# First products of the 64 late expert tiles made in the stage that builds the weights' table

**Profiler page.** How to read it: one execution, slowest core, us unless ns; L and a number is a source line. 1 busy time by engine, 2 the same in 40 slices (tenths; PEclk the granted TensorE clock), 3 DMA queues, 4 the chain that set the end, 5 groups by cost and what they waited for, 6 DMA issues and landing times. The chain is left out here.

```text
span 2315.7 us, 41345 instructions
## 1 busy us (share of the span) xinstructions
PE 2038.7 (88%) x16472; PEld 1808.0 (78%) x16472; DVE 1625.9 (70%) x2750; ACT 965.6 (42%) x1541; POOL 125.5 (5%) x109
## 2 busy tenths in 40 slices
PE   8977799988789987988788888999668999999996
PEld 4974699977568876877777778999556777999996
DVE  3758788766579876765565654899997776666665
ACT  2515443344643334332444534445563334444443
POOL 1000000000310004410001100000000000000000
PEclk9968999989889998996998889999999999999998
DMA  7571588644157853222000134776006666555553
GB/s 268 210 184 57 204 326 317 244 161 152 56 219 280 312 181 120 93 81 76 3 4 3 65 128 159 229 221 197 5 3 216 224 211 215 194 183 185 194 186 137
DMA packets 166825, 376.37 MB, mean 163 GB/s; under 512 B 12778, under 2 KB 111722, under 8 KB 155114
## 3 DMA queue, kind: packets, MB, share of 16 engines
q1 hardware_dynamic: 157426, 365.44, 45.9%
q10 hardware_dynamic: 9218, 8.40, 1.1%
HBM read 362.78 MB, written 11.01 MB: 161 GB/s over the span
## 5 line engine op out<-in xcount | busy, mean ns | idle before, releaser
L1366 ACT CAST experts_v_hi<-experts_v 128x1024 fp32r<-128x1024 f32 x128 | 134.3, 1049 | 219.0 <-DMA experts_v<-in_peer_v 112.4
L1392 DVE TENSOR_TENSOR experts_v_lo<-experts_v,experts_v_hi 128x1024 fp32r<-128x1024 f32 x128 | 156.8, 1225 | 95.0 <-ACT experts_v_hi L1366 94.1
L1340 PE MATMUL experts_py<-experts_v_hi,experts_c_hi 128*128 128x512 f32 x512 | 203.9, 398 | 18.8 <-DVE experts_v_lo L1392 17.9
L1576 PE MATMUL ffn_pa<-all_h_hi,ffn_u_hi 128*128 128x256 f32 x704 | 199.5, 283 | 7.8 <-DVE ffn_u_lo L1641 7.6
L1341 PE MATMUL experts_py<-experts_v_lo,experts_c_hi 128*128 128x512 f32 x512 | 201.3, 393 | 0.0
L1577 PE MATMUL ffn_pa<-all_h_lo,ffn_u_hi 128*128 128x256 f32 x704 | 198.1, 281 | 0.0
L1578 PE MATMUL ffn_pa<-all_h_hi,ffn_u_lo 128*128 128x256 f32 x704 | 198.1, 281 | 0.0
L1344 PE MATMUL experts_py<-experts_v_hi,experts_c_lo 128*128 128x512 f32 x512 | 158.6, 391 | 0.0
L3130 PE MATMUL route_pa<-all_h_hi,route_u_hi 128*128 128x256 f32 x512 | 146.6, 286 | 8.8 <-DVE route_u_lo L3015 8.8
L3131 PE MATMUL route_pa<-all_h_lo,route_u_hi 128*128 128x256 f32 x512 | 145.8, 285 | 0.0
L3132 PE MATMUL route_pa<-all_h_hi,route_u_lo 128*128 128x256 f32 x512 | 145.8, 285 | 0.0
(11 more groups left out here) (587 smaller groups left out, 5761.2 us busy)
## 6 DMA issues: line engine op xcount, KB each, us to landing
experts_v<-in_peer_v SPq DMA_DIRECT2D x128, 512.0 KB, 3.4
ffnw_u<-in_ffn_columns SPq DMA_DIRECT2D x44, 1024.0 KB, 7.8
ffn_ada_w<-in_ada_w SPq DMA_DIRECT2D x40, 1024.0 KB, 5.3
route_u<-in_peer_u SPq DMA_DIRECT2D x64, 512.0 KB, 3.8
experts_u<-in_peer_u SPq DMA_DIRECT2D x64, 512.0 KB, 4.4
ffnw_v<-in_ffn_rows SPq DMA_DIRECT2D x44, 512.0 KB, 8.7
l1w_w<-in_diff_w_in SPq DMA_DIRECT2D x12, 1024.0 KB, 5.1
main_mod<-in_dn_w_qkv SPq DMA_DIRECT2D x24, 512.0 KB, 3.3
```

The lines of the kernel that those rows point to most:

```text
L1340: pe.matmul(py[:, 2 * t + n, :], c_hi[:, b, part], v_hi[:, b, cols], start=start, stop=False)
L1392: dve.tensor_tensor(v_lo[:, i % 2, :], v[:, i % 2, :], v_hi[:, i % 2, :].bitcast(F32), ALU.subtract).then_inc(v_split, 1)
L1576: pe.matmul(out, u_hi[:, b, cols], h_hi[:, c, :], start=(c == 0), stop=False)
```

**Timings so far.**

| What | Value |
|---|---|
| measured time, median of three | 2320.12 us |
| span of the profiled execution | 2315.7 us |
| mean granted TensorE clock, share of full speed | 0.937 |
| TensorE busy with matmuls, over the span | 2038.7 us (88%) |
| VectorE busy, over the span | 1625.9 us (70%) |
| ScalarE busy, over the span | 965.6 us (42%) |
| table stage, first matmul to the end of its last copy | 1629.8 to 1734.65 us |
| first matmul of the expert stage | 1741.52 us |
| its early tiles, 1770 to 1830 us: matmuls, DMA share | 240, 0.66 |
| its late tiles, 2120 to 2180 us: matmuls, DMA share | 389, 0.52 |
| its last matmuls begin | 2297.37 us |

**Computes.**

```python
def _peer(x, w_q, sub_keys, u_tab, v_tab):
...
    gate = jax.nn.softmax(top_s, axis=-1)
...
        hid = jnp.einsum('td,thkd->thk', xb, u_tab[ib]).astype(jnp.float32)
        coef = (jax.nn.gelu(hid, approximate=False) * gb).astype(xb.dtype)
        return jnp.einsum('thk,thkd->td', coef, v_tab[ib])
```

**Patch.** The stage that builds the table also loads the 64 late tiles of `u`, splits them, makes their first products and gelus, and stores these in memory, one tile beside each group of four tokens. Its loops are unrolled, and the one-hot operands have two buffers in place of four. At its end it starts the loads of the first three tiles of `v` and of kept first products, into two rings that live through both stages (a `Feed` is such a ring: `begin` starts its first loads, `load` one more, `wait` waits for one). The expert stage takes 128 second products, all with kept first products; `v` and its split have three buffers in place of two, the weighted coefficients two in place of one, and their rounding is done by ScalarE in place of VectorE. Runs of three or more deleted lines are left out of the diff; they stand in the listing above.

```diff
-def experts(nc, k, name, columns, rows, h_split, early, hid_kept, kept, table, then):
+def experts(nc, k, name, feeds, kept, table, then):
+    feed_v, feed_h = feeds
+    n_tiles = len(feed_v.sources)
     ring = 3
     with Stage(nc, name) as st:
...
+        v_hi, v_lo = (st.sb(n, [P, ring, D], F32R) for n in ("v_hi", "v_lo"))
+        coef = st.sb("coef", [P, 2, S])
         c_hi, c_lo = (st.sb(n, [P, 2, S], F32R) for n in ("c_hi", "c_lo"))
-        pa = st.ps("pa", [P, 2, CW])
+        x = st.sb("x", [P, TT, D])
         py = st.ps("py", [P, TT * 2, CW])
...
+        gate, spare = feed_v.slot(n_tiles - 3), feed_v.slot(n_tiles - 2)
+        tmp = spare.rearrange("p (a n) -> p a n", a=2)
         block = st.block()
...
         @block.sync
         def _(sp):
             for i in range(n_tiles):
...
+                if i >= feed_h.ring:
+                    sp.wait_ge(weighed, i - feed_h.ring + 1)
+                    feed_h.load(sp, i)
+                if i >= feed_v.ring:
+                    sp.wait_ge(v_split, i - feed_v.ring + 1)
+                    feed_v.load(sp, i)
+            sp.dma_start(x[:], kept[0]).then_inc(x_loaded, 16)
+            sp.wait_ge(v_split, n_tiles - 2)
             sp.dma_start(gate, kept[1]).then_inc(gate_loaded, 16)
...
         @block.tensor
         def _(pe):
...
+            for i in range(n_tiles):
+                b, r = i % 2, i % ring
                 start, stop = i == 0, i == n_tiles - 1
+                pe.wait_ge(v_split, i + 1)
                 pe.wait_ge(coef_ready, i + 1)
-                pe.wait_ge(v_split, i + 1)
                 for t in range(TT):
                     part = slice(t * P, (t + 1) * P)
                     for n in range(2):
                         cols = slice(n * CW, (n + 1) * CW)
-                        pe.matmul(py[:, 2 * t + n, :], c_hi[:, b, part], v_hi[:, b, cols], start=start, stop=False)
-                        pe.matmul(py[:, 2 * t + n, :], c_hi[:, b, part], v_lo[:, b, cols], start=False, stop=False)
+                        pe.matmul(py[:, 2 * t + n, :], c_hi[:, b, part], v_hi[:, r, cols], start=start, stop=False)
+                        pe.matmul(py[:, 2 * t + n, :], c_hi[:, b, part], v_lo[:, r, cols], start=False, stop=False)
                     for n in range(2):
                         cols = slice(n * CW, (n + 1) * CW)
-                        last = pe.matmul(py[:, 2 * t + n, :], c_lo[:, b, part], v_hi[:, b, cols], start=False,
+                        last = pe.matmul(py[:, 2 * t + n, :], c_lo[:, b, part], v_hi[:, r, cols], start=False,
                                          stop=stop)
                 last.then_inc(down_done, 1)
...
         @block.scalar
         def _(act):
...
             def high_v(i):
-                act.wait_ge(v_loaded[i % 2], 16 * (i // 2 + 1))
+                feed_v.wait(act, i)
+                if i >= ring:
+                    act.wait_ge(down_done, i - ring + 1)
+                act.copy(v_hi[:, i % ring, :], feed_v.slot(i)).then_inc(v_hi_ready, 1)
+            def high_c(i):
+                act.wait_ge(weighed, i + 1)
                 if i >= 2:
                     act.wait_ge(down_done, i - 1)
...
+                act.copy(c_hi[:, i % 2, :], coef[:, i % 2, :]).then_inc(rounded, 1)
             high_v(0)
             for i in range(n_tiles):
...
                 if i + 1 < n_tiles:
                     high_v(i + 1)
+                high_c(i)
         @block.vector
         def _(dve):
...
+            def weigh(i):
+                feed_h.wait(dve, i)
+                if i >= 2:
+                    dve.wait_ge(coef_ready, i - 1)
+                dve.tensor_tensor(coef[:, i % 2, :], feed_h.slot(i), table[:, i, :], ALU.mult).then_inc(weighed, 1)
             def low_v(i):
+                r = i % ring
                 dve.wait_ge(v_hi_ready, i + 1)
-                dve.tensor_tensor(v_lo[:, i % 2, :], v[:, i % 2, :], v_hi[:, i % 2, :].bitcast(F32), ALU.subtract
+                dve.tensor_tensor(v_lo[:, r, :], feed_v.slot(i), v_hi[:, r, :].bitcast(F32), ALU.subtract
                                   ).then_inc(v_split, 1)
-            def weigh(i):
+            def low_c(i):
                 b = i % 2
...
                 dve.wait_ge(rounded, i + 1)
-                dve.tensor_tensor(c_lo[:, b, :], coef[:], c_hi[:, b, :].bitcast(F32), ALU.subtract
+                dve.tensor_tensor(c_lo[:, b, :], coef[:, b, :], c_hi[:, b, :].bitcast(F32), ALU.subtract
                                   ).then_inc(coef_ready, 1)
-                dve.wait_ge(coef_ready, i + 1)
-
+            weigh(0)
+            low_v(0)
             for i in range(n_tiles):
...
+                if i + 1 < n_tiles:
+                    weigh(i + 1)
+                low_c(i)
+                if i + 1 < n_tiles:
                     low_v(i + 1)
             dve.wait_ge(down_done, n_tiles)
...
-        then(x, v)
+        then(x, gate, spare)
...
-def peer_table(nc, k, chosen, table):
+def peer_table(nc, k, chosen, table, columns, early, hid_kept, feeds):
     per = 4
     quads = S // per
+    late = columns.shape[0] - early
+    ring, hots, banks = 3, 2, 4
+    h_hi, h_lo = k["h_hi"], k["h_lo"]
     with Stage(nc, "table") as st:
...
+        first = st.sb("first", [P, hots, per, NKEYS])
+        second = st.sb("second", [P, hots, per, NKEYS])
+        u = st.sb("u", [P, ring, D])
+        u_hi, u_lo = (st.sb(n, [P, 2, D], F32R) for n in ("u_hi", "u_lo"))
+        hid = st.sb("hid", [P, ring, S])
+        psum = st.ps("psum", [P, banks, CW])
+        pa = st.ps("pa", [P, 2, CW])
+        u_loaded = [st.sem(f"u_loaded{i}") for i in range(ring)]
+        hid_kept_done = [st.sem(f"hid_kept{i}") for i in range(ring)]
+        hot, product, stored, u_hi_ready, u_split, rows_ready, acted = (
+            st.sem(n) for n in ("hot", "product", "stored", "u_hi_ready", "u_split", "rows_ready", "acted"))
         block = st.block()
+        @block.sync
+        def _(sp):
+            for j in range(late):
+                if j >= ring:
+                    sp.wait_ge(u_split, j - ring + 1)
+                sp.dma_start(u[:, j % ring, :], columns[early + j]).then_inc(u_loaded[j % ring], 16)
+            for feed in feeds:
+                feed.begin(sp)
+            for b in range(ring):
+                sp.wait_ge(hid_kept_done[b], 16 * len(range(b, late, ring)))
         @block.vector
         def _(dve):
...
+            def low_u(j):
+                dve.wait_ge(u_hi_ready, j + 1)
+                dve.tensor_tensor(u_lo[:, j % 2, :], u[:, j % ring, :], u_hi[:, j % 2, :].bitcast(F32), ALU.subtract
+                                  ).then_inc(u_split, 1)
+            def one_hot(i):
+                b = i % hots
+                if i >= hots:
+                    dve.wait_ge(product, i - hots + 1)
                 wide = [P, per, NKEYS]
-                key = chosen[:, 0, bass.ds(i * per, per)]
-                dve.tensor_tensor(first[:, b], key.unsqueeze(2).broadcast_to(wide),
+                at = slice(i * per, (i + 1) * per)
+                dve.tensor_tensor(first[:, b], chosen[:, 0, at].unsqueeze(2).broadcast_to(wide),
                                   k["iota"][:].unsqueeze(1).broadcast_to(wide), ALU.is_equal)
                 for j in range(per):
-                    key, gate = [chosen[:, c, bass.ds(i * per + j, 1)] for c in (1, 2)]
+                    key, gate = [chosen[:, c, i * per + j:i * per + j + 1] for c in (1, 2)]
                     last = dve.tensor_scalar(second[:, b, j, :], k["iota"][:], key, gate, ALU.is_equal, ALU.mult)
                 last.then_inc(hot, 1)
...
+            for i in range(max(late, quads)):
+                if i < late:
+                    low_u(i)
+                if i < quads:
+                    one_hot(i)
         @block.tensor
         def _(pe):
-            def products(i, bank, early=False):
+            def up(j):
+                b = j % 2
+                pe.wait_ge(u_split, j + 1)
+                if j >= 2:
+                    pe.wait_ge(acted, j - 1)
+                out = pa[:, b, 0:S]
+                for c in range(KT):
+                    cols = slice(c * P, (c + 1) * P)
+                    pe.matmul(out, u_hi[:, b, cols], h_hi[:, c, :], start=(c == 0), stop=False)
+                    pe.matmul(out, u_hi[:, b, cols], h_lo[:, c, :], start=False, stop=False)
+                    last = pe.matmul(out, u_lo[:, b, cols], h_hi[:, c, :], start=False, stop=(c == KT - 1))
+                last.then_inc(rows_ready, 1)
+            def products(i):
+                b = i % hots
                 pe.wait_ge(hot, i + 1)
-                if not early:
-                    pe.wait_ge(stored, i - 3)
+                if i >= banks:
+                    pe.wait_ge(stored, i - banks + 1)
                 for j in range(per):
-                    last = pe.matmul(psum[:, bank, j * P:(j + 1) * P], first[:, bank, j, :], second[:, bank, j, :],
```

(121 more changed lines are left out.)

**After the run.** New time over old: 0.973, so faster.

After the change the kernel takes 2255.02 us (median of four runs, 2254.55 to 2258.15) against 2318.94 us before in the same comparison: a ratio of 0.973 with a 95% interval of 0.9715 to 0.9745, or 64 us less. The profiled executions span 2253.5 and 2315.7 us, 62.2 us apart.

| Stretch | Before | After | Difference |
|---|---|---|---|
| span's start to the first copy of the chosen experts (end of the routing stage), which the change doesn't touch | 1626.1 | 1627.8 | +1.7 |
| from there to the first matmul of the expert stage | 115.4 | 257.2 | +141.8 |
| first matmul of the expert stage to its closing sums | 556.6 | 351.0 | -205.6 |
| closing sums and end | 17.6 | 17.5 | -0.1 |

A forecast was written before the change was run, and what follows sets the result against it. TensorE was taken to bound nearly all of the late half of the expert stage and VectorE the table stage, with TensorE bounding the table stage after the change. +155 - 204 - 4 = -53 us gave 2268 us, between 2254 and 2295.

The forecast's parts named there:

- The mechanism: 64 first products move under the table stage, bounded by VectorE; the expert stage keeps 128 second products alone; -53 us.
- The pace of the table stage: Table stage: TensorE becomes the bound at 3.9 us a loop, with VectorE at about 2.9 and ScalarE at 2.6.
- the chain of gelu, rounding and remainder: Table stage: from a first product's end to the first product after the next, about 3 us, less than a loop.
- the four-token product: Table stage: TensorE's table work for a group of four tokens, taken as 1.0 us of the 3.9 us loop.
- The first product: Table stage: one late tile's first product (24 matmuls), taken as 2.87 us of TensorE's 3.9 us loop.
- +155 for the stage: Table stage: about 260 us where it took 105 us.
- -4 for the gap: Before the expert stage's first matmul: with first tiles loaded ahead, the 7 us gap shrinks by about 4 us.
- the wait for the first tile: Table stage's start: about 7 us until the first tile is loaded and split.
- the sum of 257 us: Table stage: 64 x 3.9 = 250 us plus about 7 us at the start, given as about 260 us.
- The way to the other side: Table stage's loop runs as a chain, about 5.2 us: 83 us more, ending at about 2350 us; slower given 0.03.
- 352 us were expected: Expert stage: 128 second products at 2.75 us with three buffers of v, where 556 us passed before: -204 us.
- The old pace: Expert stage: the early half's 3.0 us a tile; should the last stage stay there, 32 us of the gain are lost.

**Why the prediction was right, and where its steps were off.**

The forecast was 53 us less, 2268 us, in a range of 2254 to 2295 us. It came to 64 us less, and 2255.02 us lies 1 us inside the lower end. The mechanism was as forecast; the 11 us of difference are a matter of terms, given below.

**The main cause.** TensorE had idle time in the stage that builds the weights' table, since VectorE set the pace there, and the late first products now fill it. With these products and the table made one after the other in the same stage, and everything else as changed, the stage took 292.6 us and the kernel 2296.55 us; with the overlap the stage takes 244.7 us and the kernel 2255.02. These 47.9 us are most of the 64 us gained. They fit the idle time: the table alone took 104.85 us before, and its products hold TensorE for 0.81 us in each of 64 loops, 52 us, so some 53 us were free (an estimate from these two figures). The unrolled loops gave nothing by themselves: in the kernel without the overlap the table alone still took 104.4 us.

**The rest of the gain.** A third buffer for the loaded tiles of `v` in the expert stage is the next part: put alone into the kernel before, it took 15.2 us off the expert stage (14 us off the time, 2302.72 against 2316.64 us). The gap from the end of the table to the first matmul of the expert stage fell from 6.9 to 4.2 us, 2.7 us, with tiles loaded ahead; that is read from the two traces, as no run takes the early loads away alone. Together they come near the 20 us that the kernel without the overlap still gained (2296.55 against 2316.64 us). These parts were taken in different kernels and don't have to add up to the last microsecond; the earlier stages alone, which no edit touches, differed by up to 6.5 us between the traces.

**The pace of the table stage was forecast rightly in kind.** The prediction held that TensorE would bound the new loop (one first product and the table's products for four tokens), at 3.9 us, and that the chain of gelu, rounding and remainder from one first product to the next but one would not show. The loop is 3.77 us with no gap on TensorE, and the remainder is ready 1.8 us before its use. VectorE works 2.84 us of a loop (45.41 us in 16 loops) and ScalarE 2.33 us (37.35 us), where 2.9 and 2.6 were forecast. The mis-sized term is the four-token product: taken as 1.0 us, near the 1.06 to 1.16 us that its records show to the end of the pipeline, it holds TensorE for 0.81 us until the next product starts. The first product is 2.96 us in place of 2.87. Over 64 loops of 3.77 against 3.9 us that is 8 us, most of the difference between the forecast of +151 us up to the expert stage's first matmul (+155 for the stage, -4 for the gap) and the measured +141.8. The smaller terms partly cancel: the wait for the first tile, taken at 7 us, added 4.6 us (the stage's first matmul came 8.3 us after the first of the routing stage's closing copies, against 3.7 us in the kernel before), the sum of 257 us was rounded up to 260, and a slow first product, 2.3 us, was left out.

**The way to the other side was added up wrongly.** As the strongest way to a slower kernel the prediction named a loop that runs as a chain (rounding, remainder and both products one behind the other), at 5.2 us. Its own terms, 1.04, 1.23, 2.87 and 1.0 us, make 6.1 us, so such a chain would have cost about 140 us and not 83. The trace shows no such chain: the rounding and the remainder run beside the products.

**The expert stage came out as forecast:** 352 us were expected and 351.0 measured, 2.74 us a tile.

**The old pace was not the worst case.** The prediction said that 32 us would be lost if the last stage stayed at the old 3.0 us a tile. The sum is right for that pace, but without the third buffer the changed kernel doesn't keep it: with two buffers for loaded `v` it ran at 3.27 us a tile and took 2319.75 us, no faster than before. The coefficients' rounding stood on ScalarE behind the rounding of the next `v`, which put two more steps (0.40 and 0.42 us) into the round of a buffer and held `v`'s remainder back by 0.68 us. With two buffers and that rounding put first, the remainder came 0.03 us after the rounding, the tile fell to 2.90 us and the time to 2272.01 us. So the third buffer wasn't worth a fixed 15 us: here it hid what stood in the round from load to load, and in the changed kernel that round was longer.

**Two buffers and three.** The Trainium skill, "Trainium Kernel Development and Optimization", section Best Practices, advises double buffering to overlap DMA with compute. Here two buffers overlapped the loads only in part: a load landed 3.4 us after its issue, two splitting steps of 1.05 and 1.22 us followed before the buffer was free, and these 5.67 us over two buffers, 2.84 us a tile, are more than the 2.74 us that a tile takes TensorE. With a third buffer TensorE was never left waiting there.

**What to carry to other kernels.**

If VectorE bounds one stage and TensorE the next, TensorE's work that doesn't need the first stage's result can be moved into it, and the gain is the idle time of TensorE that it fills, less what it adds to the stage's start. When a stage gets shorter per tile, count again the round of each buffer (load, every step up to its release, hand-overs) over the number of buffers: a mean round of 5.78 us over two buffers is 2.89 us a tile, which shows where a tile takes TensorE 2.74 us; the late tiles before the change, which took 5.62 us with both products, left TensorE no gap with two buffers. An operation on other data can enter that round by its place in an engine's queue, as the coefficients' rounding did here.

**What had not been expected of the hardware.**

TensorE starts slowly in both stages. After 7.63 us idle it had a granted clock of 0.50 (1.2 GHz) from 1636 to 1641 us, then 1.00 (2.4 GHz), and the first product of the table stage took 5.24 us (1636.13 to 1641.37) against 2.96 later. After 5.28 us idle the first tile of the expert stage took 5.26 us (1884.99 to 1890.25) against 2.74. Engine busy time in those stretches after the change:

```profile
1636.00:1641.00 5.00, 4.87 (x23) 4.87 (x24) 4.47 (x12) 0.07 (x1) 0.00 (x0) 0.50 0.54 175
1642.00:1647.00 5.00, 5.00 (x45) 5.00 (x45) 3.18 (x7) 3.56 (x5) 0.00 (x0) 1.00 0.41 130
1885.00:1890.00 5.00, 5.00 (x12) 3.93 (x13) 3.12 (x5) 0.42 (x2) 0.00 (x0) 0.50 0.93 288
```

The matmul counts, 23 and 45 in 5 us, go with the clock's two levels. The Trainium skill, "TensorE: Matmul & The Clock Gate", section What's actually happening, names the same two, 1.2 GHz for an idle array and 2.4 GHz for a busy one, and the trace agrees with 0.50 and 1.00. Each slow start costs about 2.3 to 2.5 us; the expert stage had one before as well (granted clock 0.54 from 1741.5 to 1746 us), while the table stage's start is bound by TensorE only since the change.
